# Earlier tail weights and gathers paced by turns on the cores with 256 tokens

## What was changed

On cores with 256 tokens (`light`), the tail's weights have other places in the arena and another order of issue. The four pieces of mla_w_o and the four of rw_w_o (512 KB each) are issued in the ring of the input projections, one behind an input weight; gate loads 2 to 7 and w_out wait for earlier events than before. On cores with 512 tokens the order stays as it was. In the PEER layer of the light cores, gather j waits for gather j - 2 where j is even and for j - 3 where j is odd.

```diff
+    light = WIN < T
+    if light:
+        homes = (56, 178.25, 98, 8, 80, 106, 122, 72), (4, 158.25, 94, 166.25), (118, 134, 190.25, 150.25), (56, 60, 98, 102, 8, 12, 80, 84)
+    else:
+        homes = (56, 178.25, 98, 8, 72, 80, 106, 122), (0, 4, 154.25, 158.25), (56, 60, 178.25, 182.25), (98, 102, 8, 12, 72, 76, 80, 84)
...
+            def load_beside(n):
+                if n in (5, 6):
+                    branch_load(w_b, "mla_w_o", n - 5, w_b_ld)
+                if n in (7, 8, 9, 10):
+                    if n == 10:
+                        sp.wait_ge(total_ready, 1)
+                    branch_load(w_a, "rw_w_o", n - 7, w_a_ld)
+                if n in (11, 12):
...
+                    branch_load(w_b, "mla_w_o", n - 9, w_b_ld)
...
                 if n >= NPL:
                     w_load(n)
+                if light:
+                    load_beside(n)
...
+            def rest_of_early():
+                gate_load(2)
+                sp.wait_ge(x_done, 5)
+                gate_load(3)
+                sp.wait_ge(mla_pe, MLA_PE["qpe_up"])
+                gate_load(4)
+                sp.wait_ge(x_done, 10)
+                token_loads()
+                sp.wait_ge(x_done, 3 * GR)
+                gate_load(5)
+                sp.wait_ge(x_done, 4 * GR)
+                gate_load(6)
+                sp.wait_ge(v_done, TT)
+                gate_load(7)
+                sp.dma_start(k.x_own, io["x_own"]).then_inc(up_ld, 16)
+                for f in range(0, KT, 2):
+                    sp.wait_ge(gate_done, (2, 6, 8, 10)[f // 2])
+                    for f_ in (f, f + 1):
+                        sp.dma_start(w_out[f_], ...).then_inc(w_out_ld[f // 2], 16)
+                sp.wait_ge(gate_done, 14)
+                query_load(0)
...
-    paced, IN_FLIGHT = k.window < T, 2
+    paced = k.window < T
...
                 if paced and j >= NROWS:
-                    landing, at_least = row_slot(j - IN_FLIGHT)
+                    landing, at_least = row_slot(j - 2 - j % 2)
                     pool.wait_ge(row_ld[landing], at_least)
```

More of the change, by code:

```diff
@@ L208, in phase_trunk @@
     xo = k.view(16, [KT, C])
-    w_gate = [k.view(kb, [2 * D]) for kb in (56, 178.25, 98, 8, 72, 80, 106, 122)]
-    w_b, w_a = ([k.view(kb, [D]) for kb in at_] for at_ in ((0, 4, 154.25, 158.25), (56, 60, 178.25, 182.25)))
-    w_out = [k.view(kb, [D]) for kb in (98, 102, 8, 12, 72, 76, 80, 84)]
+    light = WIN < T
[3 more added lines that the diff above has]
+        homes = (56, 178.25, 98, 8, 72, 80, 106, 122), (0, 4, 154.25, 158.25), (56, 60, 178.25, 182.25), (98, 102, 8, 12, 72, 76, 80, 84)
+    w_gate, w_b, w_a, w_out = ([k.view(kb, [cols]) for kb in at_] for at_, cols in zip(homes, (2 * D, D, D, D)))
     NT, NB = len(TILES), 3
@@ L351, in w_load, with branch_load @@
                 sp.dma_start(ring[n % NRAW], io["w_in"][n]).then_inc(w_ld[n % NRAW], 16)
+            def branch_load(weights, name, j, loaded):
+                sp.dma_start(weights[j], io[name][j * P:(j + 1) * P, :]).then_inc(loaded, 16)
+            def load_beside(n):
[6 more added lines that the diff above has]
+                if n in (11, 12):
+                    if n == 11:
+                        sp.wait_ge(sq_ready, KT)
+                    else:
+                        sp.wait_ge(rope_ready, 2)
+                    branch_load(w_b, "mla_w_o", n - 9, w_b_ld)
             x_load(0)
@@ L389, in paced_gate_load, with query_load, token_loads @@
                     gate_load(f, (part_,))
+            def query_load(l):
+                for half in range(2):
+                    sp.dma_start(k.w_q[l][half], io["w_q"][l, half]).then_inc(k.w_q_ld[l], 16)
+            def token_loads():
+                sp.dma_start(mask, io["mask"][:, FIRST:]).then_inc(mask_ld, 16)
+                for b in range(2):
+                    sp.dma_start(k.norm2_rows[HALF[b]], io["norm2_rows"][b:b + 1].to_broadcast([C, T])).then_inc(mask_ld, 16)
+            def rest_of_early():
[16 more added lines that the diff above has]
+                    for f_ in (f, f + 1):
+                        sp.dma_start(w_out[f_], io["w_out"][f_ * P:(f_ + 1) * P, :]).then_inc(w_out_ld[f // 2], 16)
+                sp.wait_ge(gate_done, 14)
+                query_load(0)
+                sp.wait_ge(o_done, PAIRS)
+                sp.dma_start(k.subk, io["sub_keysT"]).then_inc(k.subk_ld, 16)
+                sp.wait_ge(s_scored, PAIRS)
+                sp.wait_ge(s_out, LAST)
+                sp.wait_ge(tail_pe, TAIL_PE["mla_out"])
+                query_load(1)
+                sp.wait_ge(s_done, LAST)
+                sp.wait_ge(r_done, LAST)
+                sp.wait_ge(tail_pe, TAIL_PE["rwkv_out1"])
+                query_load(2)
+                sp.wait_ge(r_out, LAST)
+                sp.wait_ge(sa_done, NCH)
+                query_load(3)
@@ new lines, in rest_of_late @@
+            def rest_of_late():
+                paced_gate_load(2, 7)
+                paced_gate_load(3, 11)
+                sp.wait_ge(x_done, 17)
+                token_loads()
+                sp.wait_ge(mla_pe, MLA_PE["qpe_up"])
+                sp.wait_ge(x_done, 5 * GR)
+                sp.wait_ge(tt_out, NX + GR)
+                sp.wait_ge(k_done, PAIRS)
+                sp.wait_ge(v_done, TT)
+                for f in range(4, KT):
+                    sp.wait_ge(sa_done, f - 3)
+                    gate_load(f)
+                sp.dma_start(k.x_own, io["x_own"]).then_inc(up_ld, 16)
+                for j in range(RT):
+                    sp.wait_ge(sa_done, min(j // 2 + 5, NCH))
+                    sp.dma_start(w_b[j], io["mla_w_o"][j * P:(j + 1) * P, :]).then_inc(w_b_ld, 16)
+                for j in range(RT):
+                    if j % 2 == 0:
+                        sp.wait_ge(gate_done, j + 2)
+                    sp.dma_start(w_a[j], io["rw_w_o"][j * P:(j + 1) * P, :]).then_inc(w_a_ld, 16)
+                for f in range(KT):
+                    if f % 2 == 0:
+                        sp.wait_ge(gate_done, 4 + f + 2)
+                    sp.dma_start(w_out[f], io["w_out"][f * P:(f + 1) * P, :]).then_inc(w_out_ld[f // 2], 16)
+                sp.wait_ge(gate_done, 2 * KT)
+                query_load(0)
+                sp.wait_ge(s_scored, PAIRS)
+                sp.wait_ge(s_out, LAST)
+                query_load(1)
+                sp.wait_ge(o_done, PAIRS)
+                sp.dma_start(k.subk, io["sub_keysT"]).then_inc(k.subk_ld, 16)
+                sp.wait_ge(s_done, LAST)
+                sp.wait_ge(r_done, LAST)
+                query_load(2)
+                sp.wait_ge(r_out, LAST)
+                sp.wait_ge(sa_done, NCH)
+                query_load(3)
@@ L408, in _ @@
             sp.wait_ge(tt_out, GR)
[L409 to L452, removed]
+            if light:
+                rest_of_early()
+            else:
+                rest_of_late()
         @block.tensor
```

## What the kernel has to compute

```python
def reference(x, ...):
    xn = rms_norm(h, norm1_w)
    p = xn @ w_in                  # 8 tiles of streams and two gates, g_a and g_b
    y_a = rwkv7_branch(...)        # delta-rule scan over the tokens, then @ rw_w_o
    y_b = mla_branch(...)          # attention with low-rank q and kv, then @ mla_w_o
    h = h + (sigmoid(g_a) * y_a + sigmoid(g_b) * y_b) @ w_out
    h = h + peer_ffn(rms_norm(h, norm2_w), ...)

def peer_ffn(hn, ...):             # per token: 8 heads x 16 picks of 16384 experts
    q = (xt @ peer_w_query).reshape(T, PEER_HEADS, 2, D_QUERY // 2)
    sc = einsum("thpd,hpnd->thpn", q, peer_sub_keys)
    ...                            # two top-16 lists, their best 16 sums, softmax to g
    u = peer_u[idx]                # 1024 floats a pick
    act = gelu(einsum("td,ted->te", x_blk, u), approximate=False)
    y = einsum("te,ted->td", g * act, peer_v[idx])
```

## Baseline

| what | value |
|---|---|
| median of 3 runs (lowest to highest) | 473.75 us (473.32 to 474.52) |
| profiled execution, its own time | 475.55 us |
| its span, slowest core (core 4, 256 tokens) | 473.7 us |
| spans of the cores with 256 tokens | 472.5, 469.7, 473.7, 472.8 us |
| spans of the cores with 512 tokens | 462.6, 461.7, 459.4, 459.2 us |
| core 4: moved, by its gathers alone | 109.91 MB, 67.11 MB |
| core 4: share of DMA in the chain of waits that ended last | 40% |
| core 4: tenths of DMA busy, 40 slices | 3953454236533889994999997888888999999864 |

### Profiler output for the unedited kernel

The page is one execution under the profiler, slowest core; times in us unless marked ns, Lnnn a source line. Parts: engine busy times, 40 slices in busy tenths (PEclk is TensorE's granted clock), DMA queues, the critical chain, the costliest instruction groups (busy, mean ns, idle before and its releaser), DMA issues.

```text
span 473.7 us, 6840 instructions; the slowest of 8 cores (459.2 to 473.7 us)
## 1 busy us (share of the span) xinstructions
PE 303.9 (64%) x2542; PEld 141.0 (30%) x2542; DVE 247.6 (52%) x644; ACT 119.8 (25%) x329; POOL 110.3 (23%) x135
## 2 busy tenths in 40 slices
PE   3486977888899986868640964544545555545454
PEld 1365755776555443334220211000000000000000
DVE  0357659775686533117999983333333333333333
ACT  0449685446754122012121110000000000000000
POOL 1281000017400000001760003333323333333330
PEclk9998788979999999979955795555555555555556
DMA  3953454236533889994999997888888999999864
GB/s 78 274 185 109 138 147 130 82 99 192 136 90 88 189 201 408 415 421 202 295 338 331 340 374 248 272 259 255 259 272 248 259 255 261 254 273 263 261 221 158
DMA packets 20840, 109.91 MB, mean 232 GB/s; under 512 B 2752, under 2 KB 4256, under 8 KB 10688
## 3 DMA queue, kind: packets, MB, share of 16 engines
q0 software_dynamic: 9504, 67.11, 46.1%
q1 hardware_dynamic: 10880, 42.09, 28.2%
q10 hardware_dynamic: 416, 0.20, 0.2%
HBM read 109.03 MB, written 0.26 MB: 231 GB/s over the span
## 4 chain that ended last, share of the span: by engine, by line
DMA 40%; issue 5%; PE 4%; POOL 4%; DVE 2%; another core or an unknown queue 0%; POOLq 0%; DVEq 0%
DMA arena<-in_peer_uv_dram,arena 40%; POOL arena L1875 3%; PE ps L1710 2%; PE ps L1654 1%; PE ps L1682 0%; POOLq L1625 0%; POOL arena L1881 0%; DVE arena L1775 0%; PE ps L1664 0%; DVE arena L1774 0%; DVE arena L1768 0%; DVE arena L1841 0%; DVE arena L1853 0%; PE ps L1675 0%
## 5 line engine op out<-in xcount | busy, mean ns | idle before, releaser
L1710 PE MATMUL ps<-arena 128*64 128x512 f32 x256 | 112.6, 978 | 113.4 <-DVE arena L1841 113.3
L1848 DVE CUSTOM_DVE_ANT_0 arena<-arena 128x1024 f32<-128x1024 f32 x64 | 78.4, 1225 | 117.2 <-DMA arena<-in_peer_uv_dram,arena 117.0
L1875 POOL DMA_INDIRECT arena<-in_peer_uv_dram,arena x62 | 74.4, 1200 | 253.9 <-DVE arena L1797 99.0
L1710 PEld LDWEIGHTS ps<-arena 128*64 128x64 f32 x256 | 20.4, 191 | 205.7 <-issue 205.7
L1750 ACT ACTIVATE arena<-arena 128x1 f32<-128x1 f32 x64 | 13.0, 203 | 199.1 <-DVE arena L1848 199.1
L481 PE MATMUL ps<-arena 128*128 128x65 f16 (+2 forms) x408 | 35.9, 250 | 9.0 <-DVE arena L1218 7.2
L481 PEld LDWEIGHTS ps<-arena 128*128 128x128 f16 (+1 forms) x408 | 28.6, 105 | 17.9 <-issue 10.4
L1585 POOL TENSOR_TENSOR arena<-arena,consts 128x256 f32<-128x256 f32 x20 | 14.4, 751 | 70.7 <-PE ps L530 59.8
L1218 DVE SCALAR_TENSOR_TENSOR arena<-arena 128x1024 f16<-128x1024 f32 (+1 forms) x18 | 20.7, 1149 | 12.9 <-ACT arena L975 12.8
L1841 DVE TENSOR_SCALAR arena<-consts,arena 128x64 f32<-128x64 f32 x64 | 19.9, 311 | 0.0
L975 ACT ACTIVATE arena<-arena 128x1024 f16<-128x1024 f32 (+1 forms) x18 | 17.6, 976 | 2.1 <-DMA arena<-in_w_in_dram 2.0
(11 more groups left out here) (332 smaller groups left out, 418.8 us busy)
## 6 DMA issues: line engine op xcount, KB each, us to landing
arena<-in_w_in_dram SPq DMA_DIRECT2D x18, 512.0 KB, 4.1
arena<-in_w_gate_dram SPq DMA_DIRECT2D x16, 512.0 KB, 5.5
arena<-in_w_q_dram SPq DMA_DIRECT2D x8, 1024.0 KB, 21.6
arena<-in_w_out_dram SPq DMA_DIRECT2D x8, 512.0 KB, 16.6
arena<-in_mla_w_o_dram SPq DMA_DIRECT2D x4, 512.0 KB
arena<-in_rw_w_o_dram SPq DMA_DIRECT2D x4, 512.0 KB
arena<-in_peer_uv_dram,arena POOLq DMA_INDIRECT x66, 7.4
arena<-in_xT_dram SPq DMA_DIRECT2D x4, 256.0 KB, 8.3
```

The costliest lines, as they stand in the source:

```text
L1710: last = pe.matmul(ps[HALF[b], 5 + b], weights[:, j % 4], rows[s][:, D + b * T:D + (b + 1) * T], start=False, stop=j == PICKS - 1)
L1848: dve.tensor_tensor_reduce(junk, rows[s][:, 0:D], xrep, 1.0, 0.0, ALU.mult, ALU.add, dots[:, j:j + 1]).then_inc(dot_done, 1)
L1875: pool.indirect_dma_start(rows[s], None, io["peer_uv"], bass.IndirectOffsetOnAxis(ap=index[:, j:j + 1], axis=0)).then_inc(row_ld[s], 16)
```

## Forecast, written ahead of the run

Gathers bound both core kinds: light cores 473.7 - 5 - 15 = about 454 us, heavy 462.6 + 7.5 = 470 us, or both about 465 if the light share rises less; predicted 467.5 us, 80% range 462 to 473.

## Measured

Slower: a run takes 0.81% more time than it did.

The changed kernel takes 478.06 us (476.91 to 479.01, 5 runs) against 473.75 us before: the ratio is 1.0081, with a 95% interval of 1.0055 to 1.0106. The change makes the kernel slower by 0.8%.

The account below looks back on a forecast made before the run.

Parts of the forecast that it names:

- What bounds the kernel: Whole kernel: light cores end it (core 4 473.7 us, slowest heavy core 462.6 us), both kinds bound by gathers at the end.
- The tail's weights save 6.5 us: Light cores' tail: TensorE's four waits for weights, 6.5 us in all, were the time to be saved by earlier loads.
- The loads beside the projections ... should cost nothing: Light cores' input projections: added weight loads use DMA engines that are half idle, so cost 0 us.
- some 5 us sooner: Light cores, start of gathers: earlier weights let them begin some 5 us sooner, the rest of the tail being compute.
- 285 GB/s with two or three gathers in flight: Light cores' gathers: new pacing lifts 261 to 285 GB/s; some 45 gathers take 3.68 instead of 4.02 us, 15 us less.
- The heavy cores pay: Heavy cores' gathers: with the bandwidth sum unchanged, 3 MB shift onto them, 7.5 us at 397 GB/s, ending at 470 us.
- The way to the other side: Heavy cores' gathers: third light gather costs them 11.5 us and 2 us, ending at 476 us; slower by over 0.3%: 0.10.
- The predicted 467.5 us: Whole kernel: forecast time after the change, 1.3% faster, 80% range 462 to 473 us.

## Review

### Why the prediction was wrong

The main cause of the measured outcome: on the light cores, whose end sets the kernel's time, gate loads 2 to 7 of 1 MB each no longer waited for points spread over the inverse and the scan: 7 MB of gate weights were issued between 112 and 148 us instead of 3 MB. TensorE then stood still three times for want of instructions, 9.8 us on core 4 (of which 8.6 us behind two late instruction packets), and ran part of what followed at a lower clock, 5 us more. On the mean of the four light cores the scan began at 162.4 us instead of 147.8. With the waits of these six loads put back and all else of the change kept, the kernel took 0.9863 of the time before instead of 1.0081.

The points of the prediction, one by one.

- **What bounds the kernel** was right for the kernel before: the light cores end it, and both kinds of core live on their gathers at the end. For the changed kernel the prediction had the light cores at about 454 us and the heavy ones, at 470 us, ending it. The heavy cores came to 470.1 us, but the light ones took 476.2 us and ended it.
- **The tail's weights save 6.5 us** was right in size. TensorE waited 1.21, 2.22, 1.80 and 1.23 us for them before; from the first step of the scan to the first gather core 4 now takes 67.2 us instead of 74.0, and the light cores 6.0 us less on the mean.
- **"The loads beside the projections ... should cost nothing"** held for those loads: with them in place and the gate loads paced, the first gathers of the light cores came 6.0 us sooner on the mean than in the kernel before (215.1 us instead of 221.1). But the step from there to gathers "some 5 us sooner" is the one that failed. It costed only the branch matrices that had been moved beside the projections. That the gate loads lost their spacing stood in the diff, and the prediction gave them no term; it held a DMA engine with free time on average to be room for more. Between 112 and 150 us the DMA share of core 4 rose from 0.46 to 0.79, with stretches at 0.98 and more; two of the 16 KB instruction packets came 4 to 5 us late, and the gathers began 6.3 us later there and 8.6 us later on the mean, not 5 sooner. With the new loads alone the kernel took 1.0178 of the time before.
- **285 GB/s with two or three gathers in flight** was too much. The pacing alone gave 264 GB/s on a light core over 300 to 450 us, against 261; from the first gather to the last it took 3.6 us less there and 6.3 us less on the mean of the light cores, not 15. "Two or three in flight" is the count at the moment of issue. The even gather waits for the same landing as its odd neighbour, so they go as a pair 1.6 us apart every 8.1 us, and when the next pair may go, the pair before is nearly through. In the changed kernel the DMA share fell from 0.90 to 0.85.
- **The heavy cores pay** was right in direction, and in size partly by luck: core 5 fell from 391 to 383 GB/s and ended 10.7 us later, the others 7.2 to 10.1 us. That is about the 7.5 us of the prediction, though the light core gained much less. The sum of both, 261 + 391 = 652 GB/s before and 267 + 383 = 650 after, stayed, as was assumed. The Trainium skill, HBM Reference, section Specifications (TRN2), gives a pair of cores about 716 GB/s together; the 650 measured here lie under it and agree with a shared limit, though these runs don't show what sets it, nor that cores 4 and 5 are such a pair.
- **The way to the other side** was a third gather that robs the heavy cores until they end at 476 us. The time did end near there, but not by that way: no heavy core of the changed kernel took more than 471.3 us in any of its five executions, and the pacing alone was faster, 0.9932 (0.9903 to 0.9961).
- **The predicted 467.5 us** is near what the kernel takes with the waits of gate loads 2 to 7 put back: an estimate from its ratio is 0.9863 x 473.75 = 467.3 us. The heavy cores set that time, as the prediction had it, but the nearness is luck in part, as the gathers of the light cores won some 6 us and not 15.

A lot of gate loads that fills the queues alike can cost far less in another stretch. With gate loads 2 and 3 waiting as before and 4 to 7 back to back behind them, an instruction packet came as late, but TensorE stood still for 0.95 us: the 256 instructions ahead of that stop lasted for 9.9 us, where they had lasted for 6.6 and 5.4 us in the changed kernel, and it went on 10.3 to 11.1 us after their beginning in each case. No run changed the density of instructions by itself.

What stays open: why an instruction packet runs 4 to 6 us late when the queues are full though it is one packet on one engine. Part of the heavy cores' delay stays open too, as their first gathers also started 0.8 to 3.9 us later in the profiled execution though their trunk is unchanged.

### What to carry to other kernels

A load that is moved earlier into free DMA time is not free because the queues have room on average: instructions come over the same 16 DMA engines, and here a stream of some 200 small matmuls in 10 us was starved by 3 or 4 MB issued within 12 to 16 us. Keep such loads in pieces of 512 KB to 1 MB, each behind its own event of the compute, as the paced gate loads are, or put them where the engine has fewer instructions to go through: 4 MB in one go stopped core 4 for 0.95 us there. Look for idle time with "issue" in the midst of a group of equal instructions, and whether it ends just behind an instruction packet, as it did here. And a limit on transfers in flight by turns is to be read as a timeline of issues, because two issues that wait for one landing are a burst.

### What the runs showed of the hardware

- One TensorE sequencer went through a 16 KB instruction packet every 5 to 8 us in the dense stretches; with the DMA engines at a share of 1.0 the next came 4 to 6 us late, and the idle time that followed was 3.9 to 4.6 us in dense stretches and 0.95 us in a sparser one.
- On core 4 TensorE went on 1.4 to 1.7 us after the end of such a packet, and it stopped behind its instructions number 2664, 2920 and 3432, which are 256 and 512 apart. The packets ahead of the last two stops began 8.0 and 7.3 us after TensorE had passed numbers 2664 and 3176; with free queues, in the kernel before, the same two began 2.9 and 3.0 us after that.
- An idle time of about 4 us cost more than itself: the granted clock behind it mixed in its lower level, and four 128x512 matmuls took 3.52 us instead of 1.98.
- The gate loads, 512 KB over 64 partitions each, filled the engines at only 223 GB/s (share 1.01, core 4 of the changed kernel, 124 to 128 us), while core 5's gathers moved 390 GB/s at a share of 1.00. A full DMA share says that the queues are full, not that bytes move fast.
